# Five of the eight contraction blocks of the last output projection computed ahead of the mixer

## The edit

Columns 0 to 639 of the mixed tile (the first two kinds of heads) are complete once the stick-breaking heads of a token tile are. The change transposes these five blocks (`mE`, copied back into `tok` by ScalarE), multiplies them with their part of the weights (`ye`), and lets VectorE add the result to the scaled `x` in place. Tiles 0 to 2 do so as fill of the last ten attention steps, but for one half of tile 2, which is computed just ahead of the mixer; tile 3 does so inside chunk 0. The three blocks of the recurrent heads stay where all eight were: three transposes, one ScalarE copy, six matmuls, and an add to `x`. The fill that was there before is finished in 78 steps instead of 82.

```diff
+EARLY = 5
+def heads_ahead(i):
+    return [("mE", i, 0), ("mE", i, 1), ("ye", i, 0), ("ye", i, 1)]
...
-     (("w", "hi"), [("hi", i) for i in range(T)])],
+     (("w", "hi"), [("hi", i) for i in range(T)]),
+     (("wo", 2, 0), []),
+     (("wo", 2, 1), heads_ahead(0) + heads_ahead(1) + heads_ahead(2)[:3])],
...
-SPREAD = [..., [(21, 68), (4, 14)]]
+SPREAD = [..., [(21, 65), (4, 13), (2, 1), (2, 3), (2, 1), (2, 3), (2, 1), (1, 1)]]
-UNITS = {"adac": 1, "adas": 2, "adag": 1, "mT": 1, "hT": 1}
+UNITS = {"adac": 1, "adas": 2, "adag": 1, "mT": 1, "hT": 1, "mE": 1, "ye": EARLY}
...
-OUT_SPREAD = [8, 4, 4, 8]
+OUT_SPREAD = [[5, 4, 3, 0], [3, 2, 2, 2]]
...
+                if kind == "mE":
+                    i, g = name[1:]
+                    if g == 0:
+                        pe.wait_ge(ob_free, g_no[2, 3 * T + i] + 1)
+                    transposes(name, [tok[:, i, k * P:k * P + P] for k in ((4,) if g else range(4))])
+                    yield
+                    return
+                if kind == "ye":
+                    i, h = name[1:]
+                    for g in range(2):
+                        freed(pe, ("mE", i, g))
+                    W = weights(("wo", 2, h))
+                    b = begin(name)
+                    for k in range(EARLY):
+                        mm = pe.matmul(b[:, :], tok[:, i, k * P:k * P + P], W[:, k, :], start=(k == 0), stop=(k == EARLY - 1))
+                        if k == EARLY - 1:
+                            mm.then_inc(pr_done, 1)
+                        yield
+                    return
...
             def output_tile(i):
-                for g in range(2):
-                    b = begin(("mT", 2, i, g))
-                    for j in range(4):
...
-                drained(pe, ("mT", 2, i, 1))
+                b = begin(("mT", 2, i, 0))
+                for k in range(EARLY, KT):
+                    if k == EARLY:
+                        pe.wait_ge(hof, i + 1)
+                    tr = pe.transpose(b[:, (k - EARLY) * P:(k - EARLY + 1) * P], tok[:, i, k * P:k * P + P], ident[:, :])
...
+                freed(pe, ("mT", 2, i, 0))
                 for h in range(2):
...
-                    for k in range(KT):
-                        mm = pe.matmul(b[:, :], hT[:, k, i * P:i * P + P], W[:, k, :], start=(k == 0), stop=(k == KT - 1))
+                    for k in range(EARLY, KT):
+                        mm = pe.matmul(b[:, :], hT[:, k, i * P:i * P + P], W[:, k, :], start=(k == EARLY), stop=(k == KT - 1))
...
             attention(2)
-            drained(pe, ("hi", T - 1))
+            whole_tile(("ye", 2, 1))
...
-                beside_it = output_tile(c - 1) if c else iter(())
+                beside_it = output_tile(c - 1) if c else (None for name in heads_ahead(T - 1) for _ in tile_matmuls(name))
...
+            def mixed_ahead(i, g):
+                b = take(act, ("mE", i, g))
+                w = P if g else 4 * P
+                release(copy(tok[:, i, 4 * P * g:4 * P * g + w], b[:, 0:w]), ("mE", i, g))
...
+            def residual_ahead(i, h):
+                b, w = take(dve, ("ye", i, h)), slice(512 * h, 512 * h + 512)
+                release(stt(x[:, i, w], x[:, i, w], ALPHA, b[:, :], ALU.mult, ALU.add), ("ye", i, h))
...
-            def mixed_half(i):
...
             def residual_half(i, h):
-                release(stt(ybuf2[:, i % 2, w], x[:, i, w], ALPHA, b[:, :], ALU.mult, ALU.add), ("y", 2, i, h))
+                release(tt(ybuf2[:, i % 2, w], x[:, i, w], b[:, :], ALU.add), ("y", 2, i, h))
...
-                    if c and m == 0:
-                        mixed_half(c - 1)
+                    if c == 0 and m == 0:
+                        residual_ahead(2, 1)
                 if c >= 2:
                     output_tile(c - 2)
                 if c:
                     residual_half(c - 1, 0)
+                else:
+                    for h in range(2):
+                        residual_ahead(T - 1, h)
                 dve.wait_ge(ho_done, HP * (c + 1))
...
             output_tile(T - 2)
-            mixed_half(T - 1)
             residual_half(T - 1, 0)
             residual_half(T - 1, 1)
             output_tile(T - 1)
```

More of the change, by code:

```diff
@@ L152 @@
 STRIPS = 4
-SPREAD = [[(4, 5)] + [(3, 4)] * 6 + [(5, 9), (2, 1), (4, 10), (2, 1), (2, 9), (2, 5)], [(15, 15), (4, 12), (4, 8), (2, 1), (2, 5), (2, 1), (2, 1), (2, 5)], [(21, 68), (4, 14)]]
+SPREAD = [[(4, 5)] + [(3, 4)] * 6 + [(5, 9), (2, 1), (4, 10), (2, 1), (2, 9), (2, 5)], [(15, 15), (4, 12), (4, 8), (2, 1), (2, 5), (2, 1), (2, 1), (2, 5)], [(21, 65), (4, 13), (2, 1), (2, 3), (2, 1), (2, 3), (2, 1), (1, 1)]]
 LEFT = [(2,), (1, 2)]
-UNITS = {"adac": 1, "adas": 2, "adag": 1, "mT": 1, "hT": 1}
+UNITS = {"adac": 1, "adas": 2, "adag": 1, "mT": 1, "hT": 1, "mE": 1, "ye": EARLY}
 def filler_schedule(L):
@@ L258, in pr_plan @@
     fillers(2)
-    chunks.extend([("wo", 2, 0), ("wo", 2, 1)])
+    jobs.append(("ye", 2, 1))
     for c in range(T + 1):
@@ L264, in pr_plan @@
         if c:
-            jobs.extend([("mT", 2, c - 1, 0), ("mT", 2, c - 1, 1), ("y", 2, c - 1, 0), ("y", 2, c - 1, 1)])
+            jobs.extend([("mT", 2, c - 1, 0), ("y", 2, c - 1, 0), ("y", 2, c - 1, 1)])
+        else:
+            jobs.extend(heads_ahead(T - 1))
         if c < T - 1:
@@ L338, in two_block_kernel @@
     for name in jobs:
-        few = name in beside or name[0] in ("kbT", "st") or name[:2] in (("mT", 2), ("y", 2))
+        few = name in beside or name[0] in ("kbT", "st", "mE", "ye") or name[:2] in (("mT", 2), ("y", 2))
         b = turn[few] % (2 if few else 8)
@@ L943, in output_tile @@
             def output_tile(i):
-                for g in range(2):
-                    b = begin(("mT", 2, i, g))
-                    for j in range(4):
[L948 to L954, removed]
-                drained(pe, ("mT", 2, i, 1))
+                b = begin(("mT", 2, i, 0))
[3 more added lines that the diff above has]
+                    tr = pe.transpose(b[:, (k - EARLY) * P:(k - EARLY + 1) * P], tok[:, i, k * P:k * P + P], ident[:, :])
+                    if k == KT - 1:
+                        tr.then_inc(pr_done, 1)
+                    yield
+                freed(pe, ("mT", 2, i, 0))
                 for h in range(2):
@@ L1151, in outputs @@
                     mm.then_inc(ho_done, 1)
-                beside_it = output_tile(c - 1) if c else iter(())
+                beside_it = output_tile(c - 1) if c else (None for name in heads_ahead(T - 1) for _ in tile_matmuls(name))
                 def feed(k):
-                    for _ in range(OUT_SPREAD[k]):
+                    for _ in range(OUT_SPREAD[min(c, 1)][k]):
                         next(beside_it, None)
@@ L1305, in tile_done @@
                     chains.append(forget_tile(name[1]))
+                elif kind == "mE":
+                    mixed_ahead(*name[1:])
                 elif kind == "mT" and name[3] == 0:
@@ L1554, in _ @@
                     b = take(act, ("mT", 2, c - 1, 0))
-                    release(copy(hT[:, 0:4, (c - 1) * P:c * P], heads(b[:, :])), ("mT", 2, c - 1, 0))
+                    release(copy(hT[:, EARLY:KT, (c - 1) * P:c * P],
+                                 b[:, 0:384].rearrange("p (j t) -> p j t", j=KT - EARLY)), ("mT", 2, c - 1, 0))
+                else:
+                    for g in range(2):
+                        mixed_ahead(T - 1, g)
                 if 1 <= c < T - 1:
@@ L1872, in tile_done @@
                     next(chains[-1])
+                elif kind == "ye":
+                    residual_ahead(*name[1:])
                 elif kind == "mT" and i == 1:
@@ L2228, in output_tile @@
                 give(ts(yb, yb, lam[:, 7:8], ALU.add, rr[:, 0:1], ALU.mult), ln_s, i + 1)
-            def mixed_half(i):
-                b = take(dve, ("mT", 2, i, 1))
-                release(dve.tensor_copy(hT[:, 4:8, i * P:i * P + P], b[:, :].rearrange("p (j t) -> p j t", j=4)),
-                        ("mT", 2, i, 1))
             def residual_half(i, h):
```

## The program it belongs to

```python
# o_nsa: 384 columns, o_sb (stick-breaking): 256, o_hg (a gated recurrence in chunks): 384
mixed = jnp.concatenate([o_nsa * jax.nn.silu(nsa_z),
                         o_sb * jax.nn.silu(sb_z),
                         o_hg.astype(x.dtype) * jax.nn.silu(hg_z)], axis=-1)
x = layer_norm(ALPHA * x + (mixed @ w_out[l]).astype(x.dtype), ln_g[l], ln_b[l])
```

## The kernel as it stood

| | |
|---|---|
| time, median of 3 runs | 1381.4 us (1378.87 to 1387.62) |
| the profiled execution's own time | 1383.62 us |
| its span | 1381.8 us |
| granted TensorE clock, mean of the span | 0.925 |
| busy: TensorE matmul, VectorE, ScalarE, GpSimd | 1223.5, 552.5, 427.6, 112.5 us |
| the output projection's matmuls (L960), 128 records | 63.6 us |

### Profiler output for the unedited kernel

One profiled execution on the slowest core, in us unless ns is written; L12 is line 12 of the kernel. 1 busy time (PEld: TensorE's weight loads), 2 busy tenths in 40 slices (PEclk: granted clock), 3 DMA queues, 4 the chain that ended last, 5 costly groups with the idle time before them and its releaser, 6 DMA issues.

```text
span 1381.8 us, 15110 instructions
## 1 busy us (share of the span) xinstructions
PE 1223.5 (89%) x5264; PEld 684.8 (50%) x5264; DVE 552.5 (40%) x1422; ACT 427.6 (31%) x1086; POOL 112.5 (8%) x140
## 2 busy tenths in 40 slices
PE   4879989999898899979999989989999899867974
PEld 1555454455564444334455555555454556445541
DVE  3234323333544320334443432112225632758871
ACT  0133013444451101222234321114344544651211
POOL 0000000000002000000000000000000000574722
PEclk8889989999998999999999999999999999856997
DMA  9321234463002422332111005241101111000000
GB/s 347 105 92 31 93 127 177 160 226 73 0 1 70 77 38 61 70 111 61 62 61 61 1 11 137 62 167 46 46 1 46 46 62 62 1 3 30 1 32 30
DMA packets 60258, 99.71 MB, mean 72 GB/s; under 512 B 12068, under 2 KB 22129, under 8 KB 60184
## 3 DMA queue, kind: packets, MB, share of 16 engines
q1 hardware_dynamic: 54370, 93.58, 21.9%
q10 hardware_dynamic: 5814, 5.18, 1.2%
HBM read 96.60 MB, written 4.08 MB: 73 GB/s over the span
## 4 chain that ended last, share of the span: by engine, by line
PE 75%; DVE 13%; ACT 6%; issue 2%; DMA 2%; ACTq 1%; POOL 0%; DVEq 0%; SPq 0%; POOLq 0%
PE PR L867 33%; PE OB L897 6%; PE PT L779 6%; PE SC L919 6%; PE PR L779 5%; PE OB L779 4%; PE SC L779 4%; PE PT L934 3%; PE PR L960 3%; DVE stage L1677 2%; DMA ring<-in_w_ada 2%; DVE d L1677 1%; DVE tok L1677 1%; DVE arena L1893 1%; PE PT L867 1%
## 5 line engine op out<-in xcount | busy, mean ns | idle before, releaser
L867 PE MATMUL PR<-ring,hT 128*128 128x512 f32 (+1 forms) x784 | 381.7, 600 | 4.8 <-ACT hT L1208 4.0
L867 PEld LDWEIGHTS PR<-ring,hT 128*128 128x128 f32 x784 | 137.7, 199 | 105.0 <-issue 87.8
L1367 ACT ACTIVATE stage<-stage,nmax 128x256 f32<-128x256 f32 (+7 forms) x200 | 103.7, 519 | 264.7 <-DVE nmax L2023 233.5
L897 PEld LDWEIGHTS OB<-arena,pts 128*128 128x128 f32 (+3 forms) x880 | 133.1, 202 | 99.9 <-issue 76.8
L867 PE MATMUL PR<-hT,ring 128*128 128x512 f32 (+1 forms) x304 | 149.9, 616 | 0.0
L1585 POOL TENSOR_TENSOR arena<-arena 128x192 f32<-128x192 f32 (+1 forms) x118 | 80.1, 679 | 798.3 <-PE OB L897 749.5
L897 PE MATMUL OB<-arena,pts 128*128 128x64 f32 (+4 forms) x880 | 131.4, 279 | 11.5 <-ACT pts L1208 11.5
L919 PE MATMUL SC<-arena 64*128 64x256 f32 (+15 forms) x432 | 114.9, 459 | 10.2 <-DVE nmax L2023 10.2
L934 PEld LDWEIGHTS PT<-ident,stage 128*128 128x128 f32 (+3 forms) x440 | 59.1, 147 | 110.7 <-issue 69.0
L934 PE MATMUL PT<-ident,stage 128*128 128x128 f32 (+3 forms) x440 | 87.2, 290 | 24.6 <-ACT stage L1339 11.8
L1208 ACT ACTIVATE pts<-PT 128x256 f32<-128x256 f32 (+7 forms) x200 | 80.9, 404 | 84.0 <-PE PT L934 62.4
(11 more groups left out here) (337 smaller groups left out, 1288.5 us busy)
## 6 DMA issues: line engine op xcount, KB each, us to landing
ring<-in_w_ada SPq DMA_DIRECT2D x12, 2048.0 KB, 8.3
ring<-in_od_w_in SPq DMA_DIRECT2D x8, 2048.0 KB, 16.7
ring<-in_w_in SPq DMA_DIRECT2D x5, 1536.0 KB, 6.9
ring<-in_ev_w_in SPq DMA_DIRECT2D x3, 2048.0 KB, 7.7
ring<-in_w_in SPq DMA_DIRECT2D x3, 2048.0 KB, 10.0
ring<-in_ev_w_out SPq DMA_DIRECT2D x2, 2048.0 KB, 10.2
ring<-in_od_w_out SPq DMA_DIRECT2D x2, 2048.0 KB, 8.0
ring<-in_w_out SPq DMA_DIRECT2D x2, 2048.0 KB, 7.7
```

The source lines that it names most:

```text
L867: mm = pe.matmul(dst, l, r, start=(k == 0), stop=(k == KT - 1))
L897: mm = pe.matmul(ob[:, h * w:h * w + w], pts[0:rows_, v % 2, n * P:n * P + P], vb, start=(n == 0), stop=(n == len(blocks) - 1))
L1367: give(act.activation(pb[:, s % NP, 0:n], zm[:, s % 2, 0:n], ACT.Exp, bias=nmax[:, row, c:c + 1], scale=-1.0, accum_out=rsum[:, row, c:c + ...
```

## Timing with the edit

Change in run time: +0.51%.

The changed kernel takes 1390.33 us (median of 14 runs, 1386.37 to 1395.36); beside it the kernel before took 1383.29 us (14 runs). The ratio is 1.0051, with a 95% interval of 1.0039 to 1.0064: the change makes the kernel slower by about 7 us.

What follows compares the result with a forecast made beforehand. It took a serial VectorE-ScalarE chain to bound the stick-breaking end, mostly VectorE the mixer, and TensorE alone the tail. Gains of -25 us and costs of +14 gave -11 us: 1370 us, range 1359 to 1382.

Steps and rivals of the forecast that it cites:

- The tail: Behind the mixer: 6 matmuls stay, about 6 us, starting near 1345.5 behind ScalarE's copy; residuals near 1352 instead of 1368, -16 us.
- Chunks 1 to 3: Mixer: TensorE falls behind VectorE in chunk 1, so moving matmuls out gives -5 us there, -4 for chunks 2 and 3.
- The stick-breaking steps: 25 matmuls exceed TensorE's idle time there, and six ScalarE copies and five VectorE sums join a serial chain: +7 us.
- the half tile ahead of the mixer: Just ahead of the mixer: finishing the half tile there was to cost +3 us.
- Chunk 0: In the mixer's chunk 0: ten matmuls between its products were to cost +4 us.
- The other side that I named: Stick-breaking steps and chunk 0: clock stays at 0.5, a moved matmul costs 1.7 us, costs reach about 32 us: 1388 us.

## Afterwards

### Why the prediction was wrong

The prediction was 1370 us, with a range up to 1382, faster by 11 us as the sum of -25 and +14; measured were 1390.33 us, slower by 7 us. The main cause is that 30 of the 40 moved matmuls, those of tiles 0 to 2, were taken from chunks whose length VectorE sets, and put ahead of the mixer, where they, and the earlier fill that makes room for them, lengthen the path. With only the last tile's five blocks computed ahead, and those 30 matmuls left where they were, the kernel took 1370.5 us, 0.9916 of the kernel before (0.9884 to 0.9948), against 1.0051 for the whole change. Between the forecast (-11) and the traces (+7.8) lie 18.8 us: 6.2 in chunks 1 to 3, 5.6 from a term that was missing, 4.2 in chunk 0, 2.2 in the tail, and 0.6 in the rest.

- **The tail, forecast at -16 us.** Six matmuls instead of 16 were to follow the last chunk, and to start earlier, behind ScalarE's copy instead of VectorE's. The mechanism was right. From the last chunk's end to the last tile's first sum it was 23.69 us and is 9.88 us: -13.8. The last six matmuls took 8.28 us instead of the 16.25 us of the 16, and not about 6, in a stretch with a mean granted clock of 0.63.
- **Chunks 1 to 3, forecast at -9 us. This step failed.** I read 2.0 us of VectorE's idle time in 10 us of chunk 1, with TensorE nearly full, as time that TensorE held it up. That was so, but there was little more of it: in the three chunks together VectorE waited 2.7 us for the projection's matmuls, and 9 us could not come of it. With 23.6 us of matmul busy time gone, the three chunks shrank by 2.8 us (chunk 1 by 1.3). VectorE's busy time in them is 67.0 us before and 65.5 us after, and of the rest its waits for ScalarE stay (6.1 us before, 6.2 us after), as do gaps between its instructions. With the 30 matmuls left in the chunks, the stretch from chunk 1 to the last tile's sum took 85.7 us, and without them 87.1 us.
- **A term that was missing: +5.6 us.** To free steps for the new work, the change ends the earlier fill four steps sooner. That moves 8 of its matmuls into a stretch with TensorE busy 95% of the time. I counted the new matmuls only. From trace to trace the growth is 3.5 to 7.0 us (253.1 to 255.1 us in three traces with the old pace, 258.6 to 260.0 us in four with the earlier end). The kernel before with this one edit took 1393.3 us, ratio 1.0087 (1.0058 to 1.0117); the stretch of that kernel up to the stick-breaking heads was 6.9 us longer, and the stick-breaking steps, relieved of the 8 matmuls, gave nothing back (66.2 to 67.8 us).
- **The stick-breaking steps, forecast at +7 us, and the half tile ahead of the mixer, at +3 us.** They cost +8.4 and +2.2 us, close to the forecast. The time of the moved matmuls led: with 24 of the 30 matmuls left out and every copy and sum kept, the steps fell by 5.7 us and the half tile's stretch by 3.4 us.
- **Chunk 0, with the last tile's ten moved matmuls, forecast at +4 us. Mis-sized: it cost +8.2 us.** Between the matmuls I had not seen a wait of 3.3 us: tile 3's transposes needed the bank that VectorE's sum of the half tile frees, and this sum stood behind a round of masks. With the sum moved ahead, chunk 0 took 22.1 instead of 27.2 us, +3.1, and the kernel 1.0036 of the one before (1.0018 to 1.0054).
- **The other side that I named** was a clock that stays at 0.5 in the stick-breaking steps and chunk 0, with 1388 us. That this is close to the measured time is luck, since its reason didn't happen: the mean granted clock rose from 0.73 to 0.93 in these steps and from 0.68 to 0.92 in chunk 0.

The sum of what the trace shows is +5.6 + 8.4 + 2.2 + 8.2 - 2.8 - 13.8 = +7.8 us.

What stays open is how much of the 5.6 us is the earlier end of the fill and how much the spread between executions, and why chunk 0 still costs 3.1 us with the sum moved ahead.

### What to carry to other kernels

A move of work pays in the place that it leaves only by what the others waited for it there. Before moving, find the engine whose busy time the length of that stretch follows, and add up its waits for the work that is to go: here 2.7 us, and the three chunks shrank by 2.8 us. The share of that work in the chain that ended last (29.2% of the chunks, an estimated 23 us) promised far more, because VectorE's own work ran beside it for almost as long. Count what is pushed aside as well as what is moved; fill that makes way for other fill lands in the neighbouring steps, and these may be full. When an in-order engine gets more work between two steps of another, look at what each new instruction waits for (a copy, a bank), since everything behind it waits too.

### What the hardware showed

In most stretches that were changed, fewer matmuls came with a lower clock, so that less time was saved than was taken out. In the stick-breaking steps the granted clock was 0.64 with 166 matmul records, 0.73 with 182, 0.75 with 192, and 0.93 with 232, but 0.87 with 248 where the new work was crowded into the last six steps; removing 16 records lowered TensorE's busy time by 2.8 us, while the same 16 added 5.0 and 7.1 us in the full stretch ahead. In chunks 1, 2 and 3 the clock fell from 0.81, 0.89 and 0.85 to 0.70, 0.73 and 0.73, and the 12 records behind them took 8.28 us (7.13 to 8.33 us in three other runs with these matmuls taken out of the chunks), against 5.42 us where the chunks had kept their matmuls. In chunk 0 the clock fell to 0.50 after TensorE had stood idle for 3.3 us. The Trainium skill, "TensorE: Matmul & The Clock Gate", What's actually happening, says that the default state is throttled and that activity releases the throttle; the trace agrees where matmuls were taken out and where TensorE stood idle.
